# Two-layer diffusion trunk: modulation pieces and weight casts moved, values and sums of two differential units issued together

**Profiler page.** How to read it: one execution, slowest core, us unless ns; L and a number is a source line. 1 busy time by engine, 2 the same in 40 slices (tenths; PEclk the granted TensorE clock), 3 DMA queues, 4 the chain that set the end, 5 groups by cost and what they waited for, 6 DMA issues and landing times.

```text
span 2784.9 us, 39853 instructions; the slowest of 8 cores (2757.1 to 2784.9 us)
## 1 busy us (share of the span) xinstructions
PE 2351.1 (84%) x11872; PEld 983.1 (35%) x11872; DVE 931.6 (33%) x1586; ACT 1328.0 (48%) x1829; POOL 531.7 (19%) x553
## 2 busy tenths in 40 slices
PE   0677737888888899999997788888888879999999
PEld 0222312333333344444455334222222224444444
DVE  2555613233223423222222565223233342323221
ACT  0445638878778711111111565887777771111110
POOL 3443111111101010211212698000000001010000
PEclk9989969899999999999998999999999999999999
DMA  9776479888755594977759541323212246223111
GB/s 176 157 146 130 87 134 146 124 135 128 127 109 118 149 298 102 109 141 121 106 123 176 129 117 58 56 54 90 78 52 75 74 122 209 72 57 95 50 53 53
DMA packets 315501, 315.78 MB, mean 113 GB/s; under 512 B 132064, under 2 KB 215136, under 8 KB 314592
## 3 DMA queue, kind: packets, MB, share of 16 engines
q1 hardware_dynamic: 151552, 236.88, 30.1%
q0 software_dynamic: 163744, 76.35, 24.4%
HBM read 324.06 MB, written 88.08 MB: 148 GB/s over the span
## 4 chain that ended last, share of the span: by engine, by line
PE 63%; ACT 9%; DMA 8%; issue 8%; DVE 5%; SPq 4%; POOL 2%; ACTq 0%; DVEq 0%; POOLq 0%; PEldq 0%; PEld 0%
PE ps L1235 23%; PE ps L1249 11%; PE ps L1145 10%; ACT arena L1360 6%; PE ps L1168 4%; PE ps L1111 4%; PE ps L1107 3%; PE ps L1151 3%; DMA arena<-xT 2%; PE ps L1035 2%; DMA arena<-l_ada_w 2%; DMA arena<-xs 2%; PE ps L1017 1%; SPq L1953 1%; SPq L1941 1%
## 5 line engine op out<-in xcount | busy, mean ns | idle before, releaser
L1360 ACT ACTIVATE arena<-ps 128x1024 bf16<-128x1024 f32 (+2 forms) x784 | 757.6, 1000 | 245.9 <-PE ps L1107 99.2
L1235 PE MATMUL ps<-arena 128*128 128x512 bf16 (+1 forms) x3168 | 647.8, 367 | 2.1 <-DVE arena L1590 2.1
L1145 PE MATMUL ps<-arena 128*128 128x512 bf16 (+6 forms) x1712 | 494.6, 377 | 35.4 <-DVE arena L1669 23.3
L1235 PEld LDWEIGHTS ps<-arena 128*128 128x128 bf16 x3168 | 309.8, 98 | 339.2 <-issue 3.5
L1438 ACT ACTIVATE arena<-ps 128x512 bf16<-128x512 f32 (+1 forms) x198 | 113.5, 573 | 497.3 <-PE ps L1235 497.1
L1249 PE MATMUL ps<-arena 128*128 128x512 bf16 (+1 forms) x1584 | 332.3, 374 | 18.8 <-DVE arena L1724 13.2
L1713 DVE TENSOR_TENSOR arena<-ps,arena 128x512 bf16<-128x512 f32 (+1 forms) x198 | 130.9, 661 | 501.0 <-PE ps L1235 472.8
L1035 PE MATMUL ps<-arena 128*128 128x512 bf16 (+1 forms) x936 | 217.1, 381 | 68.3 <-DVE arena L953 42.6
L880 POOL TENSOR_TENSOR arena<-arena 128x512 bf16<-128x512 f32 (+1 forms) x120 | 119.2, 1001 | 694.9 <-DMA arena<-xs 337.9
L1249 PEld LDWEIGHTS ps<-arena 128*128 128x128 bf16 x1584 | 157.6, 100 | 193.8 <-issue 24.0
L1107 PE MATMUL ps<-arena 96*128 96x512 bf16 (+1 forms) x592 | 194.8, 413 | 35.0 <-ACT arena L1360 30.0
(11 more groups left out here) (124 smaller groups left out, 2037.3 us busy)
## 6 DMA issues: line engine op xcount, KB each, us to landing
arena<-xs SPq DMA_DIRECT2D x288, 256.0 KB, 3.8
arena<-xT SPq DMA_DIRECT2D x96, 256.0 KB, 5.5
arena<-l_ada_w POOLq DMA_DIRECT2D x48, 512.0 KB, 8.8
xs<-arena SPq DMA_DIRECT2D x96, 256.0 KB, 2.3
wg_s<-l_ffn_w_gate POOLq DMA_DIRECT2D x44, 256.0 KB, 7.7
wu_s<-l_ffn_w_up POOLq DMA_DIRECT2D x44, 256.0 KB, 8.4
wd_s<-l_ffn_w_down POOLq DMA_DIRECT2D x44, 256.0 KB, 7.1
arena<-wg_s SPq DMA_DIRECT2D x44, 256.0 KB, 9.0
```

What stands on the lines that cost most here:

```text
L1145: ins = e.matmul(pb[bb][:, c0:c1], v, p_, start=begin, stop=fin, skip_group_check=True)
L1235: ins = e.matmul(pb[b][:, 0:N], w[:, f, c * 128:(c + 1) * 128], h[:, c, 0:N], start=(c == 0), stop=(c == 7))
L1360: e.activation(dst, src, AF.Exp, scale=SC[kind]).then_inc(FREE_A[b0].h, FREE_A[b0].up((l, 'u', g)))
```

**Old kernel.**

| | before |
|---|---|
| median of 3 runs | 2786.8 us (2779.58 to 3098.09) |
| the profiled execution's own time | 2786.41 us |
| span of its slowest core (core 3) | 2784.9 us |
| TensorE busy | 2351.1 us (84%) |
| ScalarE busy | 1328.0 us (48%) |
| VectorE busy | 931.6 us (33%) |
| GpSimd busy | 531.7 us (19%) |
| chain that ended last | PE 63%, ACT 9%, DMA 8%, issue 8%, DVE 5%, SPq 4%, POOL 2% |

**Computes.**

```python
def ada_modulation(cond, w, b):
    return jnp.split(jax.nn.silu(cond) @ w + b, 6, axis=-1)
def modulate(x, g, shift, scale):
    return rms_norm(x, g) * (1 + scale) + shift
def swiglu(h, w_gate, w_up, w_down):
    return (jax.nn.silu(h @ w_gate) * (h @ w_up)) @ w_down
def diff_attend(q, k, v, lam, scale):
    s = jnp.einsum('bqhcd,bkhcd->bhcqk', q, k).astype(jnp.float32) * scale
    p = jax.nn.softmax(s, axis=-1)
    w = (p[:, :, 0] - lam * p[:, :, 1]).astype(v.dtype)
    return jnp.einsum('bhqk,bkhe->bqhe', w, v)
def trunk_layer(x, xc, cond, cond_ctx, p, layer_idx, rows, cols, need_ctx):
    sh1, sc1, g1, sh2, sc2, g2 = ada_modulation(cond, p['ada_w'], p['ada_b'])
    h = modulate(x, p['norm1_g'], sh1, sc1)
    # layer 0: latent attention and neighbourhood attention heads
    # layer 1: windowed grouped-query and differential attention heads
    o, oc = even_mixer(...) if layer_idx % 2 == 0 else odd_mixer(...)
    x = x + g1 * o
    x = x + g2 * swiglu(modulate(x, p['norm2_g'], sh2, sc2), p['ffn_w_gate'], p['ffn_w_up'], p['ffn_w_down'])
    # the same for the context tokens in layer 0
```

**Modification.**

- Pieces: before, all 40 ran in the first attention (18, 12, 4 and 6 in its four chunks). Now 24 run there (12, 6, 0 and 6), the first of them from unit 32 on, and pieces 24 to 39 run in the first chunk of the second attention, from unit 8 on, with buffers of their own. In the first attention jobs may stand further apart (`gap`).
- Casts: those of layer 0 are issued every 8th unit (every 7th before). Those of layer 1 leave the first feed-forward stage and are issued every 4th unit of the second attention; the loads that they feed come in its last chunk. The 18 casts of the second projection's weights are issued every third step of the feed-forward stage instead of every step.
- Differential units: the values of two neighbouring units are issued in one step, and the sums of both in the next.
- The banks of the last output projection change their order.

```diff
...
                     self.ntask.setdefault(u0 + i, []).append((('F', l, 0), kd, k))
         todo = [(g, j, 0, 1) for g, j in fixed.items()]
         at = 0
-        WGRP = [range(0, 18), range(18, 30), range(30, 34), range(34, 40)] if l == 0 else [()] * 4
+        WGRP = [range(0, 12), range(12, 18), (), range(18, 24)] if l == 0 else [range(24, 40), (), (), ()]
         for ci in range(5):
             op = [('O', ci - 1, m) for m in range(8)] if ci else []
             if ci == 4:
...
             for a, b in zip(op + [None] * len(grp), grp + [None] * len(op)):
                 seq += ([a] if a else []) + ([('W', b, 0)] if b is not None else [])
             u0, u1 = self.cstart[ci], self.cstart[ci + 1]
-            lo = u0 + LA + (5 if l == 0 else 12) if ci else u0
+            lo = u0 + LA + (5 if l == 0 else 12) if ci else u0 + (32 if l == 0 else 8)
             u1 -= 20 if ci == 3 else 0
+            span = 4
+            gap = max(1, min(3, (u1 - lo) // max(1, len(seq)) - span)) if l == 0 else 1
             for i, j in enumerate(seq):
                 n = 8 if j[0] == 'O' else 4
-                span = 4
                 at = max(at, lo + i * (u1 - lo) // len(seq))
                 while any(at - 2 < y < at + span + 2 for y in fixed):
                     at += 1
                 for k in range(n):
                     todo.append((at + k * span // n, j, k, n))
-                at += span + 1
+                at += span + gap
         order = {}
         for g, j, k, n in sorted(todo, key=lambda x: x[0]):
             order.setdefault(j, len(order))
             self.at.setdefault(g, []).append((j, k, n))
-        self.jbank = {j: (JOBB, 0, 2)[j[2] % 3] if j[:2] == ('O', 3) else JOBB for j in order}
+        self.jbank = {j: (0, 2, JOBB)[j[2] % 3] if j[:2] == ('O', 3) else JOBB for j in order}
         self.jlast, self.jfirst = {}, {}
         for g, evs in self.at.items():
             for j, k, n in evs:
...
                 self.wpre.setdefault(self.G + LA + 1, []).append(('u', f))
         else:
             for f in range(NF):
-                self.wpre.setdefault(self.cstart[1] + 4 * f, []).append(('u', f))
+                self.wpre.setdefault(self.cstart[3] + 3 * f, []).append(('u', f))
                 self.wpre.setdefault(self.lastA + LA + 1 + f // 2 if f < 18 else self.G + LA + 1, []).append(('g', f))
         self.spq = {}
         for s in range(len(self.streams)):
...
     rsD = mem(171, 2048, F32)
     xr = [[mem(o, 2048, F32) for o in (119, 171, 173, 177, 179, 181, 183, 163)], [mem(o, 2048, F32) for o in (177, 179, 181, 95, 97, 99, 173, 183)]]
     mixc = cut(mem(185, 4096), 8)
-    aw = [cut(mem(177, 4096), 8), cut(mem(181, 4096), 8)]
+    aw = [[cut(mem(o, 4096), 8) for o in (177, 181)], [cut(mem(o, 4096), 8) for o in (193, 197)]]
     libt = [mem(185, 3584, F32), mem(188.5, 3584, F32)]
     ebf = mem(192, 3584, F32)
     namt = mem(196, 2944)
...
                         ins = e.matmul(out, (kB if kind == 'B' else kD)[r, h, ks], q[r, c0:c1], start=True, stop=True)
                 up(ins, b0, (l, 'u', g))
 
+            def open_acc(bb, s, kind):
+                if bb in held:
+                    free(e, bb, held.pop(bb))
+                if bb in acc:
+                    for sm, key in acc[bb]:
+                        e.wait_ge(sm.h, sm[key])
+                acc[bb] = [(ACN, (l, s, bb))] + ([(ACL, (l, s, bb))] if kind in 'AB' else [])
+
             def values(g):
                 s, first, last, pcs, tabs, width = A.units[g]
                 kind, ci, h = A.streams[s]
                 P = PT[l][g % NPT]
 
-                def open_acc(bb):
-                    if bb in acc:
-                        for sm, key in acc[bb]:
-                            e.wait_ge(sm.h, sm[key])
-                    acc[bb] = [(ACN, (l, s, bb))] + ([(ACL, (l, s, bb))] if kind in 'AB' else [])
                 if tabs:
                     e.wait_ge(PM.h, PM[l, g])
                 else:
...
                         v, bb = vD[:, kt, h, :], 4 + b
                     begin = first and bb not in opened
                     if begin:
-                        open_acc(bb)
+                        open_acc(bb, s, kind)
                         opened.add(bb)
                     ins = e.matmul(pb[bb][:, c0:c1], v, p_, start=begin, stop=fin, skip_group_check=True)
-                if kind == 'D':
-                    if first:
-                        open_acc(6)
-                    N = CH[ci][1]
-                    for b in (0, 1):
-                        ins = e.matmul(pb[6][64 * b:64 * b + 64, 0:N], MAT['ones'][:, 0:64], P[:, 512 * b:512 * b + N], start=first, stop=last, skip_group_check=True)
+                if kind != 'D':
+                    ins.then_inc(PVD.h, PVD.up((l, g)))
+
+            def sums(g):
+                s, first, last, pcs, tabs, width = A.units[g]
+                N = CH[A.streams[s][1]][1]
+                P = PT[l][g % NPT]
+                if first:
+                    open_acc(6, s, 'D')
+                for b in (0, 1):
+                    ins = e.matmul(pb[6][64 * b:64 * b + 64, 0:N], MAT['ones'][:, 0:64], P[:, 512 * b:512 * b + N], start=first, stop=last, skip_group_check=True)
                 ins.then_inc(PVD.h, PVD.up((l, g)))
 
             def job(j, k, n):
...
                         e.wait_ge(AWG[gr % 2].h, AWG[gr % 2][gr])
                     for i in range(4):
                         t, c = (k * 4 + i) // 8, (k * 4 + i) % 8
-                        ins = e.matmul(pb[b][:, 2 * t:2 * t + 2], aw[gr % 2][:, c, t * 128:(t + 1) * 128], cTb[:, 2 * c:2 * c + 2], start=(c == 0), stop=(c == 7))
+                        ins = e.matmul(pb[b][:, 2 * t:2 * t + 2], aw[l][gr % 2][:, c, t * 128:(t + 1) * 128], cTb[:, 2 * c:2 * c + 2], start=(c == 0), stop=(c == 7))
                 elif j[0] == 'S':
                     ci, h = j[1:]
                     fill(b, (l, j))
...
                 for ev in A.at.get(g, []):
                     job(*ev)
                 if 0 <= g - LA < G:
-                    values(g - LA)
+                    x = g - LA
+                    s = A.units[x][0]
+                    if A.streams[s][0] != 'D':
+                        values(x)
+                    elif (x - A.first[s]) % 2 == 0:
+                        values(x)
+                        values(x + 1)
+                    else:
+                        sums(x - 1)
+                        sums(x)
 
         def ffn_stage(l):
             for ci in range(5 - l):
...
             e.wait_ge(PSP.h, PSP[l])
             if l == 0:
                 e.dma_start(out=namt, in_=nam_d).then_inc(NAM.h, NAM.up('m'))
-            awaits = {}
+            g0 = (0, 24)[l]
 
             def ada(gr):
                 b = gr % 2
-                if gr >= 2:
+                if gr >= g0 + 2:
                     j = ('W', gr - 2, 0)
                     e.wait_ge(FULL[A.jbank[j]].h, FULL[A.jbank[j]][l, j])
                 ll, c0 = (0, 2048 + 256 * gr) if gr < 16 else (1, 256 * (gr - 16))
-                e.dma_start(out=aw[b], in_=W[ll]['ada'].rearrange("(c p) n -> p c n", p=128)[:, :, c0:c0 + 256]).then_inc(AWG[b].h, AWG[b].up(gr))
+                e.dma_start(out=aw[l][b], in_=W[ll]['ada'].rearrange("(c p) n -> p c n", p=128)[:, :, c0:c0 + 256]).then_inc(AWG[b].h, AWG[b].up(gr))
 
             wsrc = W[l]['wo'].rearrange("(k p) n -> p k n", p=128)
-            if l == 0:
-                ada(0)
-                ada(1)
+            ada(g0)
+            ada(g0 + 1)
             for k in range(8):
                 e.dma_start(out=wo[l][:, k, :], in_=wsrc[:, k, :]).then_inc(WO.h, WO.up(l))
             for g in range(A.END):
...
                     if kd == 'q':
                         pool_xsq(e, nk, x)
                 for j in A.done_at.get(g, []):
-                    if j[0] == 'W' and j[1] + 2 < 40:
+                    if j[0] == 'W' and j[1] + 2 < (24, 40)[l]:
                         ada(j[1] + 2)
-                if l == 0 and g % 7 == 6 and issued < 66:
-                    cast(0, issued)
+                if g % (8 if l == 0 else 4) == 3 and issued < 66:
+                    cast(l, issued)
                     issued += 1
-            if l == 0:
-                while issued < 66:
-                    cast(0, issued)
-                    issued += 1
+            while issued < 66:
+                cast(l, issued)
+                issued += 1
 
         def ffn_stage(l):
             issued = 0
...
                     e.wait_ge(FULL[2 * (f % 2)].h, FULL[2 * (f % 2)]['F', l, ci, 'g', f])
                     if nxt and f % 2 == 1 and f < 16:
                         pool_xsq(e, nxt, f // 2)
-                    if l == 0 and ci >= 1:
+                    if l == 0 and ci >= 1 and f % 3 == 2:
                         if issued < 18:
                             e.dma_start(out=wis[issued].rearrange("p (k n) -> p k n", k=8), in_=W[1]['win'].rearrange("(k p) (f n) -> p f k n", p=128, f=18)[:, issued]
```

(7 more changed lines are left out.)

**Outcome.** The edit saved 1.7% of the run time.

The changed kernel takes 2736.4 us (median of 4 runs, 2731.52 to 3035.28); the ratio to the kernel before is 0.9829, 95% interval 0.9815 to 0.9843, so it is 1.7% faster (before: 2783.9 us, now the median of 4 runs). The highest values of both kernels come from executions in which the cores of a die ran at a lower granted clock; the ratio leaves those out. The profiled execution took 2733.83 us, and its slowest core (core 5) spans 2732.3 us.

What follows compares the result with a forecast made beforehand. It took TensorE to bound the second attention, with transfers outlasting the units in its first chunk, and TensorE as full in the first feed-forward stage. Terms: -42 -12 -8 -27 +22 +30 -7 = -44 us, so 2743 us; range 2695 to 2795 us.

Steps and rivals of the forecast that it cites:

- The wait for the first pieces' weights: First attention: starting the pieces 32 units later, with weights already loaded, takes off 42 of 43.8 us of TensorE waits.
- The matmuls of sixteen pieces: First attention: sixteen pieces leaving frees 26 us of TensorE, counted as 12 us because ScalarE is nearly as busy.
- The clock at 8 us: First attention: the granted clock, read as 0.8 to 0.9, recovers a little, worth 8 us.
- The pairing of differential units: Second attention: fewer changes of matmul kind save 0.12 us a unit, 35 us for 288 units, counted as 27 us.
- Pieces and transfers in the second attention: Second attention: the sixteen moved pieces add 22 us of TensorE work and about 30 us of waits for transfers.
- The 22 us for the pieces' matmuls: Second attention: sixteen moved pieces add 22 us of TensorE work in a stage that TensorE bounds.
- the 30 us counted: Second attention, first chunk: 146 us of transfers against units lasting about 115 us give waits of about 30 us.
- the case against it: Second attention: loads queue behind casts, pieces stall 6 us or more each, clock falls; 2820 us, no separate chance given.
- The end of the first feed-forward stage: First feed-forward stage: it loses its casts, but TensorE was already full there; 7 us gained at its end.

**Why the time came out where it did.**

The forecast was 2743 us, from -62 us in the first attention, -7 in the first feed-forward stage and +25 in the second attention; measured were 2736.4 us, from about -55, -24 and +33. The total lay well inside the range, but several of its steps were wrong.

- **Main cause.** Two stages lose work, and one pays for both. 16 of 40 modulation pieces (each a 1 MB read and 16 small matmuls) leave the first attention, which falls from 598 to 543 us; the weight casts leave the first feed-forward stage, which falls from 544 to 519 us; the second attention takes both and grows by 33 us. Either move brings most of the gain without the other (units paired in all three): with the casts back in their old place the kernel took 2735.5 us, with the pieces back 2745.0 us, with both moved 2736.4 us (before: 2783.9 us).
- **The first attention's 55 us.** The largest part of what the pieces cost there is the turn of the one PSUM bank that all background jobs use; the forecast had no term for it. Before, one free step lay between most jobs; VectorE, in order behind masks that wait for ScalarE, had not read the bank yet, and TensorE stood at the head of the next job. With all 40 pieces back the stage took 597 us; with all 40 and one more free step after each job, at the same distance and with the same work, 555 us, and these waits fell from 47.1 to 13.2 us. In the changed kernel, with fewer pieces and the wider gap that they allow (the two were not run apart), they are 21.0 us (6.6 + 5.2 + 4.9 + 4.3). At the rate of that pair of runs (42 us of stage for 34 us of waits) the 26 us of waits that the change removes are worth about 32 of its 55 us, an estimate. Leaving out the loads and most of the matmuls of sixteen pieces brought 8 us; the rest is not divided.
- **The wait for the first pieces' weights was priced at 42 us: wrong.** The step took 43.8 us of waits in the trace as time to be had. With the pieces started at unit 0 again, the wait came back (36.9 us) and the stage took 547 us against 543 us. That run also spreads the pieces wider and has 7 us less of waits for the bank (14 against 21 us), so the weights may be worth some 12 us, an estimate at the rate above, but not 42. What stood in the way: without the wait for weights, TensorE stands 11.1 us for ScalarE at the head of the stage, which itself waits 10.6 us for a load, and over the stage its waits for ScalarE are 58 us instead of 34 us (medians of the cores).
- **The matmuls of sixteen pieces at 12 us: too much.** With their loads left out the stage fell from 597 to 591 us, with most of their matmuls out too to 589 us. The price of about 0.1 us apiece, 26 us in all, was misread: at full clock four of them together delay the next matmul by 0.10 us. Timeline of the kernel before:

```profile
528.87 0.24 PE L1176 MATMUL ps<-ctb,arena 128*128 128x2 bf16 x4
528.97 0.59 PE L1145 MATMUL ps<-arena 128*128 128x512 bf16 x2
```

- **The clock at 8 us: right in direction, and about right in size by an estimate.** The granted clock of the stage went from 0.89 to 0.93; its digits on the page before, read as 0.8 to 0.9, start with a 6. TensorE's busy time fell by 15 us (468 to 453), of which the matmuls of sixteen pieces took 6 us when they were left out; about 9 us stay for the clock. It follows the pauses: after a 2.36 us wait of TensorE it was 0.60 and 0.55 in the next two windows of 2 us. So a wait costs more than its length: one more step of room took 34 us of waits away and also 12 us of TensorE's busy time (464 to 452) for the same matmuls.
- **The pairing of differential units at 27 us: wrong, though its price a unit was right.** Two units take 2.16 us of TensorE instead of 2.40 us, as forecast, yet with the pairing undone the stage took 572.1 us against 572.8 us. The step assumed that TensorE's rate in dense stretches carries over to the stage. The first 30% is bound by transfers (DMA share 0.93). In the rest, pairing took only 9 us off TensorE's busy time, as the granted clock fell from 0.97 to 0.99 unpaired to 0.95 to 0.96 paired, and the waits for ScalarE and for VectorE's copies grew by 9 us. Pauses of up to 2.7 us at the ends of differential streams are a cost of their own: with VectorE's copies of the numerators ahead of the mask, and the units paired, the stage took 549 us and the kernel 2706.5 us. The unpaired order has nearly the same pauses, and the early copies were not tried in it, so why the pairing gained nothing stays partly open. Without pieces in the stage it may gain: 532 us paired with casts, against 539 us before, but other things differ there too.
- **Pieces and transfers in the second attention at +52 us: right in kind, about a quarter too high.** With the pieces taken out of that stage it fell from 573 to 532 us, 40 us; with the casts out, from 573 to 545 us, 28 us. The 22 us for the pieces' matmuls used the same misread price. The waits came near the 30 us counted: TensorE stood 24.6 us for piece weights in the first 30% of the stage, far from the 100 us of the case against it, in which every piece stalls.
- **The end of the first feed-forward stage at 7 us: mis-sized.** It measured 24 us, and 27 us with the casts put back alone. The forecast gave the 7 us no working. What it missed is that the backlog of casts (37.7 us to landing) slows the residual loads at the end of the stage (11.0 us against 4.3 us), for which VectorE then stood 24.0 us. TensorE's waits for VectorE went from 22.5 to 2.9 us, and the granted clock of the last 70 us, 0.85 before, was 1.00 after. Beside the moved pieces the casts' move is worth nothing to the total, as the second attention pays it back: 2735.5 us without it against 2736.4 us.

That the total came so near was in part luck, as the errors offset each other. A gain of 42 us was credited to a wait worth a fraction of it, while the turn of the bank, which the sum did not have, gave about 32 us (the estimate above); and the pairing's missing 27 us were made up by the feed-forward stage and by cheaper pieces. As a check on what the change is worth, the kernel with all pieces in their old places, casts moved, units paired and room after each job takes 2703.8 us, faster than the change itself.

**What to carry to other kernels.**

When an in-order engine runs background jobs through one buffer, leave the reader time between the last write of one job and the first of the next, and count that time on the reader's own queue, behind whatever stands ahead of it there. Put copies that free a shared buffer ahead of work that waits for another engine. A wait read from a trace is time to be had only if nothing else would have held the engine there; undo the one thing by itself before crediting it, and see that the undoing moves nothing else.

**What the runs showed of the hardware that was not expected.**

- Pauses of TensorE of only 1.85 and 2.36 us were followed by some 3 to 4 us at a granted clock of 0.52 to 0.63, near or at the lower level of 1.2 GHz. The Trainium skill, "TensorE: Matmul & The Clock Gate", A second HAM failure mode: psum-queue depth-cycling, tells of short idles between groups of matmuls that cycle through PSUM banks making the clock swing; the trace agrees, with these numbers, and both pauses here are waits for a bank.
- Sixteen transfers of 1 MB read each, spread over the first attention (DMA share 0.74 over the stage, 0.8 to 1.0 in its first 180 us), cost it only 7 us. In the second attention, where sixteen pieces stand close together in the first chunk at a DMA share of 0.93, the casts beside them cost 28 us (573 against 545 us).
